# Two weight buffers used once where the split x lay, and a page buffer that joins the ring five chunks later

### What is the reference?

```python
h = rms_norm(x, norm_mix)
z = h @ w_in                                   # 2048 x 7168: q, k, v of attention; q, f, i, g of a recurrence
o_att = attend(...)                            # 8 heads, differential; the samples read paged keys and values
o_rnn = hgrn2_recurrence(...)                  # 8 heads, state 128 x 128
x = x + concat([o_att, o_rnn]) @ w_out         # 2048 x 2048
g = rms_norm(x, norm_ffn) @ w_gate             # 2048 x 5632, then a causal conv of 3 taps
x = x + (silu(conv(g)) * (h2 @ w_up)) @ w_down # w_up 2048 x 5632, w_down 5632 x 2048
x = x + sigmoid(rms_norm(x, norm_ple) @ w_ple_gate) * (p @ w_ple_proj)
```

### Which lines change?

Two raw buffers are added, each used for one chunk: `gates` over the last quarter of `hT_hi` (chunk 71) and `turned gates` over the last quarter of `hT_lo` (chunk 72). Both wait until chunk 55 has been used (`w_used`). The first write of `g_nat` on ScalarE then also waits until chunk 71's `w_lo` is made, and the first write of `gT` until chunk 72's is. `hx` moves behind `p_mine`, and `square` and `conv_smp` move behind the turned mix. The pages buffer may be used from chunk 75 on instead of chunk 70. The ring so becomes:

| chunk | buffer | SP waits for |
|---|---|---|
| 70 | decay | w_lo of 56 |
| 71, 72 | gates, turned gates | chunk 55 used |
| 73, 74 | fa, fb | w_lo of 57, 58 |
| 75 | pages | `ap` of the second head group |
| 76, 77 | kept, kept | w_lo of 59, 60 |
| 78, 79, 80 | window 1, window 1, kept | w_lo of 62, 63, 64 |
| 81 to 86 | window 2, window 2, consts, window 3, window 3, decay | w_lo of 65 to 70 |

Chunks 78 to 86 take the buffer of the chunk 16 before them; from 87 on it is 14, as before, and from 117 on 13. No instruction of an engine is added but the waits; the transfers, splits and matmuls are the same in number, size and order.

```diff
-RAW_SLOTS += [("keys", C_OUT - 4, C_FFN - 1), ("queries", C_OUT - 1, C_OUT), ("pages", C_OUT + 14, C_FFN + 38)]
+RAW_SLOTS += [("keys", C_OUT - 4, C_FFN - 1), ("queries", C_OUT - 1, C_OUT), ("pages", C_OUT + 19, C_FFN + 38)]
+RAW_SLOTS += [("gates", C_OUT + 15, C_FFN), ("turned gates", C_OUT + 16, C_FFN + 1)]
...
+def home_until(name):
+
+    return max(c for c in range(C_END) if RAW_WHERE[RAW_RING[c][0]] == name) + 1
...
+    sb("kept_to_gates", [P, at_gates], F32, gates_ctx)
+    w_gates = sb("w_raw_gates", [P, CK, COLS], F32, gates_ctx)
+    sb("kept_to_gT", [P, at_gT - words[gates_ctx]], F32, gates_ctx)
+    w_turned = sb("w_raw_turned", [P, CK, COLS], F32, gates_ctx)
+    w_raw += [w_keys, w_queries, pages[:, :, :], w_gates, w_turned]
...
+            elif RAW_WHERE[s] in ("gates", "turned gates"):
+
+                sync.wait_ge(w_used, end_of("V", NG - 1) + 1)
...
+                    if j == 0:
+                        act.wait_ge(lo_ready, home_until("gates"))
...
-                if n > 0:
+                if n == 0:
+                    act.wait_ge(lo_ready, home_until("turned gates"))
+                else:
                     act.wait_ge(flag("conv_done"), n)
```

More of the change, by code:

```diff
@@ L302, in program @@
 def program(nc, a, o):
-    ctx, mix_ctx, late_ctx, first_ctx, early_ctx, turned_ctx, keys_ctx = [ExitStack() for _ in range(7)]
+    ctx, mix_ctx, late_ctx, first_ctx, early_ctx, turned_ctx, keys_ctx, gates_ctx = [ExitStack() for _ in range(8)]
     words = {}
@@ L415, in program @@
     p_mine = sb("p_mine", [M, PLE], F32, late_ctx)
+    hx = sb("hx", [P, CK, M], F32, late_ctx)
     skip(at_hT)
     w_window = [sb(f"w_raw_window{i}", [P, CK, COLS], F32, late_ctx) for i in range(KT // CK - 1)]
+    at_gates = words[late_ctx]
     g_nat = sb("g_nat", [M, 2, COLS], F32, late_ctx)
@@ L422, in program @@
     w_window += [sb(f"w_raw_window{KT // CK - 1 + i}", [P, CK, COLS], F32, late_ctx) for i in range(KT // CK - 1)]
+    at_gT = words[late_ctx]
     gT = sb("gT", [P, CK, M], F32, late_ctx)
@@ L426, in program @@
     actT = sb("actT", [P, CK, M], F32, late_ctx)
-    hx = sb("hx", [P, CK, M], F32, late_ctx)
-    square = sb("square", [M, COLS], F32, late_ctx)
-    conv_smp = sb("conv_smp", [P, 2, FT, SLOTS], F32, late_ctx)
     skip(at_tok)
@@ L440, in program @@
     tap = sb("tap", [P, 2, CK, OWN], F32, late_ctx)
+    skip(at_qT + 2 * KT * M)
+    square = sb("square", [M, COLS], F32, late_ctx)
+    conv_smp = sb("conv_smp", [P, 2, FT, SLOTS], F32, late_ctx)
     w_raw += [w_decay, fa[:, :, :], w_consts, fb[:, :, :]] + [w_window[x * (KT // CK - 1) + i] for i in range(KT // CK - 1) for x in range(2)]
@@ L452, in program @@
     w_queries = sb("w_raw_queries", [P, CK, COLS], F32, keys_ctx)
-    w_raw += [w_keys, w_queries, pages[:, :, :]]
     keys_ctx.close()
+    sb("kept_to_gates", [P, at_gates], F32, gates_ctx)
[3 more added lines that the diff above has]
+    w_raw += [w_keys, w_queries, pages[:, :, :], w_gates, w_turned]
+    gates_ctx.close()
     sb("before_xT", [P, at_tok], F32, first_ctx)
```

### What did one profiled run look like?

One profiled execution on the slowest core, in us unless ns is written; L12 is line 12 of the kernel. 1 busy time (PEld: TensorE's weight loads), 2 busy tenths in 40 slices (PEclk: granted clock), 3 DMA queues, 4 the chain that ended last, 5 costly groups with the idle time before them and its releaser, 6 DMA issues.

```text
span 1004.0 us, 11367 instructions; the slowest of 8 cores (995.4 to 1004.0 us)
## 1 busy us (share of the span) xinstructions
PE 982.1 (98%) x4608; PEld 660.9 (66%) x4608; DVE 675.3 (67%) x604; ACT 607.7 (61%) x574; POOL 172.2 (17%) x143
## 2 busy tenths in 40 slices
PE   9999999999999999999999999999999999999987
PEld 8777777777777777778766566666666554444544
DVE  3847275586344663424269899989888777777777
ACT  4664474563414644142567887778787766566675
POOL 0100504100000000000100266654333320000000
PEclk9999999999999999999999999999999999999999
DMA  9736545534242343578589999999999999999993
GB/s 243 249 126 203 194 163 176 179 135 168 105 148 94 126 151 121 189 229 281 183 235 342 340 338 334 338 339 336 338 332 337 336 339 334 340 339 335 340 328 119
DMA packets 37547, 247.93 MB, mean 247 GB/s; under 512 B 5254, under 2 KB 5539, under 8 KB 9140
## 3 DMA queue, kind: packets, MB, share of 16 engines
q1 hardware_dynamic: 33784, 238.08, 70.9%
q0 software_dynamic: 3712, 9.14, 2.9%
HBM read 244.44 MB, written 2.81 MB: 246 GB/s over the span
## 4 chain that ended last, share of the span: by engine, by line
PE 69%; DMA 22%; DVE 4%; ACT 3%; issue 1%; SPq 1%; ACTq 0%
PE product L778 24%; PE product L768 10%; PE product L761 10%; PE product L762 10%; PE product L779 9%; DMA w_raw_window<-in_w_down 7%; DMA w_raw_window<-in_w_up 3%; DMA w_raw<-in_w_down 3%; DMA w_raw_decay<-in_w_ple_gate 3%; DMA fb<-in_w_ple_gate 3%; ACT w_hi L905 2%; DVE w_lo L1237 2%; DMA w_raw<-in_w_in 2%; PE scratch L591 2%; PE scratch L627 1%
## 5 line engine op out<-in xcount | busy, mean ns | idle before, releaser
L1237 DVE TENSOR_TENSOR w_lo<-w_raw,w_hi 128x2048 fp32r<-128x2048 f32 x92 | 210.7, 2294 | 175.2 <-ACT w_hi L905 174.9
L905 ACT ACTIVATE w_hi<-w_raw 128x2048 fp32r<-128x2048 f32 (+2 forms) x96 | 175.7, 1833 | 137.1 <-PE product L778 61.3
L1237 DVE TENSOR_TENSOR w_lo<-w_raw_window,w_hi 128x2048 fp32r<-128x2048 f32 (+1 forms) x74 | 171.4, 2329 | 31.8 <-ACT w_hi L905 31.5
L905 ACT ACTIVATE w_hi<-w_raw_window 128x2048 fp32r<-128x2048 f32 (+1 forms) x74 | 139.6, 1892 | 46.1 <-DMA w_raw_window<-in_w_down 24.8
L761 PE MATMUL product<-w_hi,h2T_hi 128*68 128x512 f32 x416 | 164.8, 396 | 2.6 <-ACT w_hi L905 2.5
L762 PE MATMUL product<-w_hi,h2T_lo 128*68 128x512 f32 x416 | 164.0, 394 | 0.0
L778 PE MATMUL product<-w_hi,hT_hi 128*128 128x512 f32 x384 | 153.6, 400 | 1.6 <-ACT w_hi L905 1.3
L778 PE MATMUL product<-w_hi,hT_lo 128*128 128x512 f32 x384 | 151.2, 394 | 0.0
L768 PE MATMUL product<-w_lo,h2T_hi 128*68 128x512 f32 x416 | 113.8, 395 | 1.6 <-DVE w_lo L1237 1.4
L778 PE MATMUL product<-w_lo,hT_hi 128*128 128x512 f32 x384 | 93.2, 395 | 0.0
L778 PEld LDWEIGHTS product<-w_hi,hT_hi 128*128 128x128 f32 x384 | 72.2, 188 | 25.5 <-issue 6.9
(11 more groups left out here) (270 smaller groups left out, 1350.0 us busy)
## 6 DMA issues: line engine op xcount, KB each, us to landing
w_raw<-in_w_in SPq DMA_DIRECT2D x52, 1024.0 KB, 5.6
w_raw_window<-in_w_down SPq DMA_DIRECT2D x21, 1024.0 KB, 34.2
w_raw_window<-in_w_gate SPq DMA_DIRECT2D x20, 1024.0 KB, 21.0
w_raw_window<-in_w_up SPq DMA_DIRECT2D x19, 1024.0 KB, 22.1
w_raw<-in_w_gate SPq DMA_DIRECT2D x11, 1024.0 KB, 20.9
w_raw<-in_w_up SPq DMA_DIRECT2D x10, 1024.0 KB, 20.9
w_raw<-in_w_down SPq DMA_DIRECT2D x9, 1024.0 KB, 35.0
w_raw_window<-in_w_out SPq DMA_DIRECT2D x6, 1024.0 KB, 9.2
```

The lines of the kernel that those rows point to most:

```text
L905: return nc.scalar.activation(out, in_, f, **kw)
L1237: dve.tensor_tensor(flat(lo, c)[:, h:], flat(raw(c), c)[:, h:], flat(hi, c)[:, h:].bitcast(F32), ALU.subtract).then_inc(lo_ready, 1)
```

### How long did it take before?

| chunk | buffer | SP waits for |
|---|---|---|
| 56, 57, 58 | decay, fa, fb | first use |
| 59, 60, 61 | kept, kept, keys | w_lo of 50, 51, 52 |
| 62, 63 | window 1, twice | first use |
| 68, 69 | window 3, twice | first use: V's third chunk used |
| 70 | pages | first use: `ap` of the second head group, on TensorE |
| 71, 72, 73 | decay, fa, fb | w_lo of 56, 57, 58 |
| 74, 75 | kept, kept | w_lo of 59, 60 |
| 76, 77, 78 | window 1, window 1, kept | w_lo of 62, 63, 64 |

### What did the forecast say?

Late transfers were taken to bound the kernel: 10.8 us of lead at chunk 78, 6.7 left after chunks 87 to 92, all reaching the end. 1005.9 - 6.7 = 999.2 for the profiled execution; median 1003.4 to 996.7 us, range 992.5 to 1001.0.

### Did it help?

The kernel with the change takes **996.63 us**, the median of five runs (995.91 to 997.34), against 1003.37 for the kernel before, timed beside it five times (1000.45 to 1006.82). The medians lie 6.7 us apart. All times and ratios compared here leave out disturbed runs, in which some cores ran at a lower granted clock; three later jobs were disturbed throughout and give no time.

A forecast was written before the change was run, and what follows sets the result against it.

The forecast's parts named there:

- The bound and the hole: Late transfers set the end; DMA engines idle at 495 to 505 us because SP holds chunk 70 until `ap` ends.
- What the ring takes back: Chunks 87 to 92 are issued at unchanged times; tightest is 92, so 14.2 - 7.5 = 6.7 us of lead stays.
- rival 1: Transfers in the nearly empty queue take 9 to 11.2 us, leaving 3.0 to 5.2 us of lead; chance 0.16.
- The lead reaches the end: In the late stream, splits and products can follow earlier weights, so the 6.7 us lead comes off the end in full.
- Costed at nothing: ScalarE's wait ahead of the first `g_nat` write has 12 us of cover; the wait for `gT` comes later still.
- rival 4: Transfers beside the w_out stage slow its splits, 0.54 us each over 17 splits: 2.5 us slower, 1005.9; chance 0.05.
- The neighbour: Early transfers might be paid for by the core sharing the memory domain, gaining nothing; judged unlikely, as its queue rests too.
- The lead at chunk 78: Chunk 78 lands at 530.1 us instead of 540.9, so the stream is 10.8 us ahead there.
- What a lone transfer takes: A chunk can't land less than 6.8 us after issue; 7.5 us was taken for the nearly empty queue at 87 to 92.
- Where the chain turns: The chain that ended last turns to transfers at about 840 us instead of 762.
- The reserve of 0.27 us a chunk: Late splits and products need about 2.84 us a chunk where weights come every 3.11; some 21 us over 78 chunks.
- What a dry queue costs: A transfer in a nearly empty queue takes 7.5 us; a queue delivers one chunk per 3.11 us.

The follow-up runs named there:

- the kernel with the fifteenth buffer: The changed kernel plus one more raw buffer over the turned mix from chunk 87 on, `tap` moved behind it: 992.35 us, 0.9936 of the kernel before.

### Why the prediction came out

**Right, and shown.**
- *The bound and the hole.* The hole ends where TensorE's `ap` ended, because SP held its head: the issue follows the end of `ap` by 0.06 us on every core, and with the page wait left at chunk 70 the hole stays, buffers or none (1.0009). The issues came at 492.68, 495.66 and 496.03 for 494.25, 497.3 and 497.7, all 1.6 us early with the whole core.
- *What the ring takes back.* The tightest place lies at 87 to 92, with the issues unmoved at 30.4 us after `w_lo` of 62, and 6.9 and 7.3 us to landing for 87 and 92 where 7 to 8 were forecast. From 87 to 99 every issue comes as long after `w_lo` of 62 as before, to 0.1 us in the mean of the cores, and that is where the lead goes: 9.3 us on average at 86, 8.3 at 87, 6.0 at 92, 5.6 at 94. On core 0 it was 8.4 at 87, for at most 8.5, and 7.0 at 92 for 6.7. One sign of rival 1 did show, 9.3 us for chunk 91, but it goes out 2.2 us behind 90, and the lead that stays is above that rival's 3.0 to 5.2. The landings of the kernel with the fifteenth buffer, put at that place, confirm it; its time, 0.9936 for 0.990 to 0.992, does not.
- *The lead reaches the end.* 6.0 us at 92 and 5.9 at 223, the last chunk.
- *Costed at nothing.* The waits on ScalarE are free, `w_lo` is 2.29 us for all of 57 to 73 on every core: rival 4 is out.
- *The neighbour.* The Trainium skill (HBM Reference, Specifications (TRN2)) gives a core some 358 GB/s when both cores of a memory domain stream. Core 0 measured 336 and 339 GB/s in its two late stretches, in the same order and somewhat under that figure. All eight spans fell, by 0.9 to 10.7 us in the profiled executions, so no core ended later for another's early transfers.

**Off: the size of four terms.**
- *The lead at chunk 78* was forecast as 10.8 and was 10.0 on core 0, 9.0 on average. Chunk 78 landed 7.7 us after its issue, not 6.8, as 77 had landed only 2.4 us ahead of it (527.01 and 529.39). Nor are all cores like core 0: before, chunk 78 came 16.6 us after `w_lo` of 62 on average, 17.7 on core 0, and the least time to landing from 87 to 95 was 13.4 against 14.2. I took core 0's 14.2 for all, which is some 0.8 us too much and about what the gain by the ratio lies below the forecast (5.6 and 6.7); that this is the reason is argued, not shown.
- *What a lone transfer takes.* The prediction took core 0's 6.8 us for the least that a chunk can need. It is no floor: chunk 70, which meets an empty queue, landed after 5.2 to 7.3 us on the eight cores before and after 4.8 to 6.5 in the changed kernel, and chunk 88 of core 0 after 6.4. The 7.5 that went into the sum was about right all the same: chunk 92 took 7.3 us on core 0 and 6.7 to 8.0 on the others.
- *Where the chain turns.* It was forecast to turn to transfers at 840 us, 78 later than before, and turned at 792; up to 788 GpSimd's conv stood in it, which the forecast didn't see. TensorE's matmuls tell nearly the same: they keep above 90 in 20 us up to 840 us, before up to 800, and fall to some 80 behind that. So the late work caught up in 30 to 40 us. The reserve of 0.27 us a chunk was too small; by these numbers it was 0.5 to 0.7, an estimate (6.7 us over 30 to 40 us at 3.11 a chunk). What else sets it stays open. That the lead reaches the end didn't hang on it.
- *What a dry queue costs.* The prediction gave a nearly empty queue 7.5 us a transfer and full flow after that. The page move alone shows less for the first (4.8 us on the slowest core, up to 6.5 on the others) and then, on that core, three chunks 4.8, 3.8 and 3.5 us apart. In the change it shows once, as the 0.80 and the 274 GB/s after 550 us, and there the lead at 92 came out as forecast all the same. In the page move alone, where I expected about 4 us and got 0.7, it took half of the lead by chunk 78. That is near to the mechanism of rival 1, in a place where I hadn't looked for it.

The median came to 996.63 for 996.7. The two agree closer than the working deserves, and to that extent by luck: the forecast took 6.7 us off one execution 2.5 us above the median, and the runs before lie 6 us apart.

### What carries over to other kernels?

When the late part is bound by transfers, look for idle DMA time *before* it and ask what the issuing queue's head waits for; a buffer helps only if nothing in order ahead of it waits, and a wait moved away helps only if a buffer fills the place (in one job 0.9993 and 1.0009 alone, and 0.9965 with the move and one buffer; 0.9944 for the whole change in its own). Then go forward and find the least time from issue to landing: that, less a lone transfer's, is the most of the lead that can pass (here 7.4 us by the forecast and 7.0 on core 0), and the next buffer belongs there.

### What did the runs show of the hardware?

A queue that has run dry doesn't come back at its rate. With 1024 KB transfers issued as fast as the ring allowed (page move alone, core 6), the first landed 4.8 us after its issue and the next 4.8, 3.8, 3.5 and 3.1 us apart, so four chunks took 15.2 us instead of 12.4. Over the cores they took 13.5 to 15.2, so the restart cost 1 to 3 us beyond the pause itself. Whether it is the restart as such or that only one to three transfers were in flight, these runs don't tell apart. Nor does a busy share show this: at 555 to 560 us of the changed kernel the engines are busy all the time and move 274 GB/s, where the full queue moves 336. The Trainium skill (DMA: Bandwidth & Descriptors, Anatomy of one DMA — SWDGE (gpsimd) path) fits a transfer by a fixed 2.0 us and its bytes at 436 GB/s, an estimate of 4.4 us for this size. That is the path of another queue than SP's. The lone transfers here, chunk 70 in the kernel before, in the changed kernel and with the page move alone, took 4.7 to 7.3 us; they differ from core to core of one execution by as much as from kernel to kernel.

Two jobs differ. The same kernel before took 1003.4 us in one and 999.5 in the other, and the chunks from 92 to 223 flowed in about 407 us in the kernels of the first and in 403 to 405 in those of the second; differences of this size are no result unless they come from one job.
